# Order of the first loads, and where the input rows are turned, in a hybrid decoder layer

**Profile.** One profiled execution on the slowest core, in us unless ns is written; L12 is line 12 of the kernel. 1 busy time (PEld: TensorE's weight loads), 2 busy tenths in 40 slices (PEclk: granted clock), 3 DMA queues, 4 the chain that ended last, 5 costly groups with the idle time before them and its releaser, 6 DMA issues.

```text
span 1763.4 us, 27844 instructions
## 1 busy us (share of the span) xinstructions
PE 1644.9 (93%) x11307; PEld 1500.8 (85%) x11307; DVE 820.6 (47%) x1526; ACT 645.0 (37%) x1131; POOL 122.7 (7%) x155
## 2 busy tenths in 40 slices
PE   3999998999999999899978997998988999999998
PEld 2788887999999999899867775665687999999998
DVE  2777779433523344644458982221156323223232
ACT  1666666322224321323425553333333333122220
POOL 0000000000000000000060004223000000000000
PEclk9999999999999999999968998898889999999999
DMA  9224230344434453233222008586312233223331
GB/s 317 96 96 179 108 125 20 120 162 166 144 113 143 151 171 128 70 110 113 95 70 79 1 1 225 174 230 189 106 48 60 84 95 105 74 72 95 88 99 67
DMA packets 183689, 202.27 MB, mean 115 GB/s; under 512 B 9830, under 2 KB 167245, under 8 KB 181005
## 3 DMA queue, kind: packets, MB, share of 16 engines
q1 hardware_dynamic: 167573, 111.67, 20.9%
q0 software_dynamic: 11680, 89.10, 14.9%
q10 hardware_dynamic: 4352, 0.34, 0.2%
HBM read 195.86 MB, written 31.40 MB: 129 GB/s over the span
## 4 chain that ended last, share of the span: by engine, by line
PE 84%; DVE 9%; ACT 2%; issue 2%; DMA 2%; SPq 1%; ACTq 0%; DVEq 0%; PEldq 0%
PE PS L824 19%; PE PS L826 18%; PE PS L825 18%; PE PS L785 3%; PE PS L786 3%; PE PS L787 3%; PE PS L771 3%; PE PS L1159 3%; PE PS L1113 2%; PE PS L1088 1%; PE PS L1136 1%; SPq L580 1%; PE PS L1056 1%; ACT DEC L1469 1%; DMA HN<-in_cmp_w 1%
## 5 line engine op out<-in xcount | busy, mean ns | idle before, releaser
L824 PE MATMUL PS<-HNH,WHI 128*128 128x272 f32 x1408 | 408.7, 290 | 7.6 <-DVE HNL L1675 6.6
L825 PE MATMUL PS<-HNL,WHI 128*128 128x272 f32 x1408 | 406.7, 289 | 0.0
L826 PE MATMUL PS<-HNH,WLO 128*128 128x272 f32 x1408 | 406.3, 289 | 0.0
L1288 ACT ACTIVATE WHI<-WR 128x1024 fp32r<-128x1024 f32 (+3 forms) x144 | 164.8, 1152 | 323.0 <-DMA WR<-in_ffn_in 128.7
L824 PEld LDWEIGHTS PS<-HNH,WHI 128*128 128x128 f32 x1408 | 267.1, 190 | 10.3 <-issue 7.5
L825 PEld LDWEIGHTS PS<-HNL,WHI 128*128 128x128 f32 x1408 | 267.7, 190 | 0.0
L826 PEld LDWEIGHTS PS<-HNH,WLO 128*128 128x128 f32 x1408 | 267.6, 190 | 0.0
L1603 DVE TENSOR_TENSOR WLO<-WR,WHI 128x1024 fp32r<-128x1024 f32 (+3 forms) x144 | 192.5, 1343 | 158.8 <-ACT WHI L1288 157.8
L1611 DVE TENSOR_TENSOR PT<-PS,PT 64x512 fp32r<-64x512 f32 x256 | 176.4, 689 | 61.2 <-ACT PT L1295 58.4
L824 PE MATMUL PS<-HIDH,WHI 128*128 128x272 f32 x704 | 202.4, 288 | 0.0
L826 PE MATMUL PS<-HIDH,WLO 128*128 128x272 f32 x704 | 202.4, 287 | 0.0
(11 more groups left out here) (344 smaller groups left out, 2565.2 us busy)
## 6 DMA issues: line engine op xcount, KB each, us to landing
WR<-in_ffn_in SPq DMA_DIRECT2D x88, 512.0 KB, 3.7
WR<-in_ffn_out SPq DMA_DIRECT2D x32, 704.0 KB, 4.3
out_dil_s<-in_cache_dil_kv POOLq DMA_DIRECT2D x8, 2044.0 KB, 9.2
WR<-in_w_in SPq DMA_DIRECT2D x14, 648.0 KB, 6.0
BIG<-in_cache_dil_kv SPq DMA_DIRECT2D x8, 512.0 KB
WR<-in_w_out SPq DMA_DIRECT2D x8, 512.0 KB, 3.4
out_dil_s<-in_cache_dil_kv POOLq DMA_DIRECT2D x8, 508.0 KB, 5.1
out_win_s<-in_cache_win_kv POOLq DMA_DIRECT2D x8, 508.0 KB, 5.7
```

Of the source, the lines that this page charges most:

```text
L824: pe.matmul(out, a[0], b[0], start=first, stop=False)
L825: pe.matmul(out, a[0], b[1], start=False, stop=False)
L826: return pe.matmul(out, a[1], b[0], start=False, stop=last)
L1288: act.activation(WHI[:, sl, 0:n], RAW[:, sl, 0:n], ACT.Copy).then_inc(w_hi, 1)
```

**Starting point.**

| what | value |
|---|---|
| median of 3 runs | 1779.52 us (1779.82, 1779.52, 1765.4) |
| the profiled execution | 1765.19 us, span 1763.4 us |
| TensorE busy over the span | 1644.9 us (93%) |
| TensorE busy from 130 to 220 us | 90.00 of 90.00 us |
| VectorE and ScalarE busy from 130 to 220 us | 65.68 and 58.19 us |
| issues of the two gathers of sequence 0 | 7.12 and 8.51 us |
| issues of the two gathers of sequence 1 | 26.98 and 28.22 us |
| load of x, 2048 KB, from issue to landing | 9.8 us |
| queue of the gathers, 8 to 12 us and 12 to 15 us | 0.23 and 1.06 MB |

**Reference program.**

```python
def compress(rows, w1, b1, w2):
    pieces = rows[:, :n_p * CMP_STRIDE].reshape(B, n_p, CMP_STRIDE, H, dh)      # pieces of 16 rows
    pieces = pieces.transpose(0, 1, 3, 2, 4).reshape(B, n_p, H, CMP_STRIDE * dh)
    w1 = w1.reshape(n_sub, CMP_STRIDE * dh, CMP_HIDDEN)
    hid = b1
    for c in range(n_sub):                                                     # n_sub = 2
        hid = hid + jnp.einsum('bphf,fe->bphe', pieces[:, c:c + n_cmp], w1[c])
    return jnp.einsum('bnhe,ed->bnhd', jax.nn.silu(hid), w2)

def trunk(x, ...):
    x = x + 0.5 * swiglu(rms_norm(x, norm_gain[l, 0]), ffn_in[l, 0], ffn_out[l, 0])
    mix, st = token_mixer(rms_norm(x, norm_gain[l, 1]), ...)                    # holds compress()
    ...
```

**Patch.** The identity for the turns and CW1 are loaded directly behind the page table, and both first gathers are issued without waiting for x. x is loaded in five pieces into buffers that are free at that time, once both sequences' rows have landed. TensorE turns it in nine steps, within chunks 17, 19, ... 33 of the compression, and VectorE copies it out there. The first two chunks' pieces may be turned before CW1 has been split.

```diff
-        XIN = BIG[:, 0:5 * D].rearrange("p (t n) -> p t n", t=5)
+        XIN = [WR[:, 10240:11264], QTR[:, 4608:5632], VV[:, :, :].rearrange("p a b -> p (a b)")[:, 2176:3200],
+               CV[:, 4:8, :, :].rearrange("p b c n -> p (b c n)"), GB[:, :, :, :].rearrange("p a b c -> p (a b c)")[:, 0:D]]
+        X_AT = lambda i: 17 + 2 * i
+        x_bank = lambda i: 6 + X_AT(i) // 4 % 2
...
-            sp.dma_start(XIN[:, 0:4, :], I["x_prompt"][0].rearrange("(t p) n -> p t n", p=P)).then_inc(ld["x"], 16)
-            sp.dma_start(XIN[0:NS, 4, :], I["x_sample"].rearrange("b t n -> (b t) n")).then_inc(ld["x"], 16)
-            sp.dma_start(ident, I["consts"][:, 0:P]).then_inc(ld["x"], 16)
-
-            sp.wait_ge(ld["x"], 48)
+            sp.dma_start(ident, I["consts"][:, 0:P]).then_inc(ld["page"], 16)
             sp.dma_start(CW1, I["cmp_w1"][0].rearrange("v (c p) e -> p v c e", p=P)).then_inc(ld["cw1"], 16)
+
+            sp.wait_ge(g_rows[0], 32)
+            sp.wait_ge(g_rows[1], 32)
+            for t in range(4):
+                sp.dma_start(XIN[t], I["x_prompt"][0, t * P:(t + 1) * P, :]).then_inc(ld["x"], 16)
+            sp.dma_start(XIN[4][0:NS, :], I["x_sample"].rearrange("b t n -> (b t) n")).then_inc(ld["x"], 16)
...
             for b in range(NB):
-                if b == 1:
-                    pool.wait_ge(x_ev, KD + 1)
...
-            for k in range(KD):
-                if k >= 6:
-                    pe.wait_ge(x_ev, k - 5)
-                for tt in range(4):
-                    pe.transpose(PS[:, k % 6, tt * P:(tt + 1) * P], XIN[:, tt, k * P:(k + 1) * P], ident)
-                pe.transpose(PS[:, 6, k * NS:(k + 1) * NS], XIN[0:NS, 4, k * P:(k + 1) * P], ident[0:NS, 0:NS])\
-                    .then_inc(x_tr, 1)
+            def turn_x(i):
+                if i == 0:
+                    pe.wait_ge(ld["x"], 80)
+                else:
+                    pe.wait_ge(x_ev, i)
+                bank = x_bank(i)
+                if i < KD:
+                    for t in range(4):
+                        mm = pe.transpose(PS[:, bank, t * P:(t + 1) * P], XIN[t][:, i * P:(i + 1) * P], ident)
+                else:
+                    for k in range(KD):
+                        mm = pe.transpose(PS[:, bank, k * NS:(k + 1) * NS], XIN[4][0:NS, k * P:(k + 1) * P],
+                                          ident[0:NS, 0:NS])
+                mm.then_inc(x_tr, 1)
...
-            pe.wait_ge(x_ev, KD + 1)
...
             def hidden(X, after):
                 pe.wait_ge(ev_dve, 2 * (X + 1))
+                if X == 0:
+                    pe.wait_ge(cw_parts, 3)
...
             def second(n):
+                turned = sum(X_AT(i) < 4 * n + 4 for i in range(KD + 1))
+                if turned:
+                    pe.wait_ge(x_ev, turned)
...
-            pe.wait_ge(cw_parts, 3)
             for X in range(2):
                 for p in range(2):
                     turn_pieces(X, p)
...
+                for i in range(KD + 1):
+                    if X == X_AT(i):
+                        after[0] = lambda i=i: turn_x(i)
                 hidden(X, after)
...
             for X in range(2):
                 for p in range(2):
                     evac_hi(X, p)
+            act.wait_ge(cw_parts, 3)
```

More of the change, by code:

```diff
@@ L731, in _ @@
         def _(pe):
-            pe.wait_ge(ld["page"], 48)
+            pe.wait_ge(ld["page"], 64)
             pe.wait_ge(ix, 1)
@@ L736, in _ @@
             mm.then_inc(ix, 1)
-            pe.wait_ge(ld["x"], 48)
-            for k in range(KD):
-                if k >= 6:
-                    pe.wait_ge(x_ev, k - 5)
-                for tt in range(4):
-                    pe.transpose(PS[:, k % 6, tt * P:(tt + 1) * P], XIN[:, tt, k * P:(k + 1) * P], ident)
-                pe.transpose(PS[:, 6, k * NS:(k + 1) * NS], XIN[0:NS, 4, k * P:(k + 1) * P], ident[0:NS, 0:NS])\
-                    .then_inc(x_tr, 1)
+            def turn_x(i):
[12 more added lines that the diff above has]
+                mm.then_inc(x_tr, 1)
             def rms(r):
@@ L1568, in _ @@
             V = nc.vector
-            dve.wait_ge(ld["page"], 48)
+            dve.wait_ge(ld["page"], 64)
             V.tensor_copy(PTF[:, :], PTI[:, :]).then_inc(ix, 1)
@@ L1573, in _, with x_copied @@
                             ALU.mult, ALU.add).then_inc(ix, 1)
-            for k in range(KD):
-                dve.wait_ge(x_tr, k + 1)
-                V.tensor_copy(XT[:, k, 0:TP], PS[:, k % 6, :]).then_inc(x_ev, 1)
             V.memset(HIDC[:, :, 255:256], 0.0)
-            V.tensor_copy(XT[:, :, TP:T], PS[:, 6, 0:KD * NS].rearrange("p (k t) -> p k t", k=KD)).then_inc(x_ev, 1)
+            def x_copied(i):
+                dve.wait_ge(x_tr, i + 1)
+                if i < KD:
+                    V.tensor_copy(XT[:, i, 0:TP], PS[:, x_bank(i), :]).then_inc(x_ev, 1)
+                else:
+                    V.tensor_copy(XT[:, :, TP:T], PS[:, x_bank(i), 0:KD * NS].rearrange("p (k t) -> p k t", k=KD))\
+                        .then_inc(x_ev, 1)
             def square(r, k):
@@ L1634, in _ @@
                         evac_lo(X + 2, p)
+                for i in range(KD + 1):
+                    if X == X_AT(i):
+                        x_copied(i)
                 if X % 2 and X >= NCH - 16:
```

**After the run.** Change in run time: +0.58%.

The kernel after takes 1784.80 us (median of 12 runs, 1778.01 to 1794.31) against 1775.16 us before (12 runs, 1765.4 to 1781.49): ratio 1.0058, 95% interval 1.0036 to 1.0080. It is slower by 0.6%, about 10 us. In the profiled executions (1765.19 us before, 1783.68 us after) the sum for the first norm, which follows the compression, starts at 308.74 us instead of 296.26 us. These 12.5 us can be followed in the trace; what comes behind them is the same work, and its length scatters between executions (1452 to 1473 us over the eight traces shown here).

What follows compares the result with a forecast made beforehand. Bounds: the time to the first product, through CW1's load, and the compression, where TensorE is always busy. 7.6 us gained less 4.0 for turns gave about 4 us less in 1780; the stated forecast was 1772 us, between 1758 and 1782.

Steps and rivals of the forecast that it cites:

- the first product 7.6 us earlier: Start of the compression: first product near 38 us instead of 45.60 us, 7.6 us earlier.
- When CW1 lands: Load ahead of the split: CW1, issued near 2.7 us and slowed by both gathers, lands near 25 us.
- its 50 GB/s: CW1's load beside the gathers: the remainder of its 2.1 MB moves at 20 to 50 GB/s.
- Behind the landing come the same 10 us up to the end of the split.: From CW1's landing to the split's end: 10 us, as before, with turning and ScalarE's copies overlapping the split.
- the 12.7 of the prediction: From CW1's landing to the first product: 10 us plus some 2.8 us of VectorE's first remainders, about 12.7 us.
- this starvation: DMA queues: beside a gather CW1's queue got 0.06 MB in 3 us, 20 GB/s, the gather's 1.08 MB.
- The turns cost 4.0 us: Compression, where TensorE is always busy: four turns take 0.44 us, the nine steps of x 4 us.
- VectorE's free time: Compression: VectorE, busy 65.68 of 90 us, has the room for its copies of x.
- The strongest way to the other side: Gathers hold CW1 until near 35 us; first product at 47.7 us, kernel 6 us more, 1785 us; no separate chance.
- within 1%: Whole kernel: time after within 1% of before, chance 0.83.
- The number that was stated: Whole kernel: 1772 us expected, beside a net of about 4 us less in 1780.

**Why the prediction was wrong.**

It said 1772 us, 1758 to 1782, with a gain of some 4 us; the kernel takes 1784.8 us, 10 us more than before. The main cause is two waits: CW1, the weights of the first product, came early, but the start then waited for eight small loads, which held the first product of the compression back by 9 us, and TensorE stalled for 4.9 us behind the copies of x. With both waits taken out, and nothing else changed, the kernel takes as long as before (ratio 0.9995, 0.9967 to 1.0022).

Two steps of the prediction failed. It had the first product 7.6 us earlier, and it came 2.0 us later; it had the turns of x at 4.0 us, and they cost 9.1.

- **When CW1 lands.** The prediction had it land near 25 us, held up by the gathers but not till their end. It landed at 27.4 us. The outcome held, 2.4 us late, but in part by luck: the prediction left 0.6 MB for the time beside the gathers, and at the 20 GB/s that it had read from the trace these take 30 us; its 50 GB/s stands in no row. What happened is that the gathers' rows came only after 12 us, so that 0.47 MB more of CW1's queue moved between 11 and 14 us, and the last 0.27 MB took from 14 to 27.4 us, at 20 GB/s.
- **"Behind the landing come the same 10 us up to the end of the split."** This is the first step that failed, and the larger. Once CW1 is early, the split is not released by it: ScalarE, TensorE and VectorE also wait for eight small loads, and these landed at 36.3 us. The prediction carried over the wait that ended last before, and did not look at which of the others in front of the same instructions would now end last. The first product started at 47.6 us, where 38 were predicted and 45.6 was measured before. With the waits for the small loads put where the tiles are first used, it started at 38.5 us, and the kernel took 0.9989 of the time before (0.9951 to 1.0027). There it came 11.2 us behind CW1's landing, not the 12.7 of the prediction, as ScalarE's table load of 1.28 us was done ahead of the landing: so the near match with the predicted 38 us comes of two errors that cancel, a landing 2.4 us late and a tail 1.5 us short.
- **What held the small loads.** They are 4352 packets in a queue that got about one packet for each one of the gathers' (203 to 203 in 8 us, 101 to 115 in 4 us), and those are of 14.5 KB. The prediction had read this starvation from the rows of CW1's queue, and applied it to CW1 alone. With the second gather issued behind the small loads, these landed near 26 us and the kernel took 1.0023 of the time before (0.9985 to 1.0061). The Trainium skill, in "DMA: Bandwidth & Descriptors", section "Queues, rings and completion order", says that each DMA engine goes round the queues that have work, packet by packet. The near equal counts of the small loads and the gathers agree, if the packets of the profile are those of the page, which no run here shows; CW1's queue got only 109 packets in the 8 us.
- **The turns cost 4.0 us.** This is the second step that failed. As transposes they do: with every second turn put into the other PSUM bank, so that no product has to wait for a copy, they cost 4.3 us. But in the kernel after the nine steps cost 9.1 us. The missing 4.9 us were lost four times in the second product of the compression, which has to wait for the copy of the turn just ahead of it, as they share a PSUM bank. The prediction took VectorE's free time (65.68 of 90 us busy) as proof that its copies are free. An average says nothing about when a copy comes in VectorE's order: it sits behind remainders that wait for pieces turned late in the same chunk, and TensorE waits 0.98 us for it. The 20 chunks in which the turns lie took 87.42 us, 82.56 with every second turn in the other bank, and 78.28 before.
- **A term that was left out.** From the first product to the first call of the second product the kernel after takes 20.93 us, before 19.63. TensorE starts its products 0.43 us apart up to 53.3 us after, and only up to 48.3 us before; then 0.24 us apart. The cause of these 1.3 us is not shown, and they may be chance. Two other kernels with the same start, edited only in the turns that come later, took 19.99 and 20.16 us. TensorE waited 7.6 us just ahead of its first product after and 1.6 us before, but a kernel in which it waited 8.2 us took 19.62 us.
- **The strongest way to the other side** was priced at 1785 us, first product at 47.7 us, and 1784.8 and 47.6 us were measured. Its shape was right (the gathers hold back a load that the start needs, until they end), its load was not: it was to be CW1, and it was the small ones. It had no chance of its own, and the range ended at 1782, below its price. The measured 0.6% falls in the class "within 1%", which had 0.83. Much of the agreement is chance: it was 6 us more than 1779.5, the median of three runs of before, and 1784.8 is 10 us more than 1775.2, the median of twelve; it had the turns at 4.0 and not 9.1 us.
- **The number that was stated.** 7.6 less 4.0 from 1780 gives 1776 us, not 1772; nothing in the prediction leads to the further 4 us.

The sum in the traces: 2.0 us at the first product, 1.3 us in the first products, 9.1 us in the 20 chunks with the turns, together 12.4 of the 12.5 us by which the sum for the first norm starts later. That is at the upper part of what the timed runs allow (6 to 14 us). Left open is whether the turns of x could be placed in the compression at less than 4.3 us; it wasn't tried.

**What to carry to other kernels.**

When a change moves the load that ends a wait, list everything else that the same instructions wait for and ask of each when it will now arrive; with one semaphore over many small loads, whoever needs any of them waits for the last. Here the small scattered loads finished with the large gathers beside them, and both remedies took the loss away: to wait for them where they are used, or to issue the second gather behind them. Work moved into a stretch that TensorE fills costs its own length at least, plus any wait on a copy whose place in another engine's order is late: look at the bank and at the order, not at the engine's busy share.

**What the runs showed of the hardware.**

- A load of 1 KB, the last issued of eight small ones, took 28.52 us from issue to the full count of their semaphore, beside 8.4 MB of gathers. The 0.34 MB of the eight landed near 26.0 us with 4.2 MB of gathers in flight, near 36.3 with 8.4 MB.
- The granted clock and the pace of the products agree where the clock is on record. Windows from 50 to 56 us of the kernel after:

```profile
50.00:52.00 2.00, 2.00 (x8) 1.65 (x7) 0.40 (x1) 0.51 (x1) 0.00 (x0) 0.50 0.00 0
52.00:54.00 2.00, 2.00 (x10) 1.57 (x8) 1.27 (x2) 0.68 (x2) 0.00 (x0) 0.64 0.00 0
54.00:56.00 2.00, 2.00 (x13) 1.68 (x12) 0.64 (x2) 1.18 (x2) 0.00 (x0) 1.00 0.00 0
```

Here the granted clock is 0.50 (1.2 GHz) while products start 0.43 us apart, and 1.00 (2.4 GHz) when they start 0.24 us apart. With both losses taken out, products started 0.43 us apart from 39.48 to 44.8 us as well, and yet this window has 1.00:

```profile
34.00:46.00 12.00, 6.53 (x22) 5.27 (x23) 9.42 (x16) 3.90 (x8) 0.00 (x0) 1.00 0.73 262
```

This 1.00 is no measured clock. The first record of the clock in that trace starts at 44.89 us, and a stretch without a record counts as 1.00; the pace changes at the same place. In all eight traces the recorded rise to 1.00 lies between the last product start at the slow pace and the first at the quick one, less than 1 us apart. The Trainium skill, in "TensorE: Matmul & The Clock Gate", section "Seeing it yourself", warns that such clock events have been seen to be unreliable on trn2; these traces show no disagreement at the first rise. Ahead of the first record the starts of the products are the only sign.
